# Last three pieces of a block multiplied by token tile, and one more low half on GpSimd

## The edit

In the last chunk of a by-token product, the three last pieces (the second one of the chunk before, and both of the last chunk) are now multiplied for token tile 0 first and then for tile 1, where before only the last two were. The first of the three is counted as multiplied after its matmuls on tile 1. The waits for a chunk's input move into the helper. Separately, the low half of the second piece of the chunk after a norm (g0, g1, z; not layer 0's g0) is made by GpSimd behind its small operations of that norm, where VectorE made it before.

```diff
--- before.py
+++ after.py
@@ -148,12 +148,12 @@
 PIECES = [(kind, j, m) for kind, j in PLAN if kind not in NOT_WEIGHTS for m in range(2)]
 INDEX = {x: n for n, x in enumerate(PIECES)}
 PLAIN = ("w1", "w2", "lru", "rw")
-POOL_LO = [("g0", 0, 0), ("g1", 0, 0), ("z", 0, 0)]
+POOL_LO = [(kind, 0, m) for kind in ("g0", "g1", "z") for m in range(2)]
 SPLIT_AT = {}
 LO_AT = {}
 for _n, _x in enumerate(PIECES * L):
     if _x[0] not in PLAIN:
-        _who = "pool" if _x in POOL_LO else "dve"
+        _who = "pool" if _x in POOL_LO and (_n == 0 or _n // 2) else "dve"
         SPLIT_AT[_n] = len(SPLIT_AT)
         LO_AT[_n] = (_who, sum(w == _who for w, _ in LO_AT.values()))
 SPLITS = list(SPLIT_AT)
@@ -777,24 +777,42 @@
                                    [x[:, 0, 512 * h:512 * (h + 1)] for x in w], first and m == 0, False)
                 last.then_inc(s_piece, 1)
 
-            def by_token(kind, j, src, first, last_chunk):
-                if last_chunk:
-                    return token_last(kind, j, src)
-                for m in range(2):
+            def by_token(kind, j, src, first, n, ready=None):
+                if j == n - 1:
+                    return token_last(kind, j, src, ready)
+                if ready:
+                    ready(j)
+                for m in range(1 if j == n - 2 else 2):
                     token_piece(kind, j, m, src, first)
 
-            def token_last(kind, j, src):
-
-                ws = [take(kind, j, m) for m in range(2)]
-                for t in range(NT):
+            def token_last(kind, j, src, ready):
+
+                pieces = ((j - 1, 1), (j, 0), (j, 1))
+
+                def part(i, w, t, h):
+                    jp, m = pieces[i]
+                    return mm3(banks[4 + 2 * t + h][:, :], [x[:, held(kind, jp) + m, t * P:(t + 1) * P] for x in src],
+                               [x[:, 0, 512 * h:512 * (h + 1)] for x in w], False, i == 2)
+
+                ws = []
+                for i, (jp, m) in enumerate(pieces):
+                    if i == 1 and ready:
+                        ready(j)
+                    ws.append(take(kind, jp, m))
                     for h in range(2):
-                        for m, w in enumerate(ws):
-                            last = mm3(banks[4 + 2 * t + h][:, :], [x[:, held(kind, j) + m, t * P:(t + 1) * P] for x in src],
-                                       [x[:, 0, 512 * h:512 * (h + 1)] for x in w], False, m == 1)
-                            if t == 1 and h == 1:
-                                last.then_inc(s_piece, 1)
-                            elif m == 1:
-                                last.then_inc(s_acc, 1)
+                        last = part(i, ws[i], 0, h)
+                        if i == 2:
+                            last.then_inc(s_acc, 1)
+                for h in range(2):
+                    last = part(0, ws[0], 1, h)
+                last.then_inc(s_piece, 1)
+                for h in range(2):
+                    for i in range(1, 3):
+                        last = part(i, ws[i], 1, h)
+                        if h == 1:
+                            last.then_inc(s_piece, 1)
+                        elif i == 2:
+                            last.then_inc(s_acc, 1)
 
             def ffn(i):
                 for kind, j in ffn_items(i):
@@ -818,8 +836,8 @@
                     else:
                         if j == 0 and (i or layer[0]):
                             pe.wait_ge(*at(s_lny, 3 * NT * i))
-                        pe.wait_ge(*at(s_hl, i * (NF // 2) + j + 1))
-                        by_token(kind, j, hT, j == 0, j == NF // 2 - 1)
+                        by_token(kind, j, hT, j == 0, NF // 2,
+                                 lambda c: pe.wait_ge(*at(s_hl, i * (NF // 2) + c + 1)))
 
             def ln_turn(n, between=None):
 
@@ -1221,8 +1239,7 @@
 
                 pe.wait_ge(*at(s_gnr, 1))
                 for j in range(4):
-                    pe.wait_ge(*at(s_ml, j + 1))
-                    by_token("mix", j, merged_r, j == 0, j == 3)
+                    by_token("mix", j, merged_r, j == 0, 4, lambda c: pe.wait_ge(*at(s_ml, c + 1)))
                 memory_values(2)
                 ln_turn(1)
                 memory_values(3)
@@ -1281,9 +1298,7 @@
                 values(3)
                 project(1, 1)
                 project(2, 0)
-                project(2, 1)
-                pe.wait_ge(*at(s_oe, 4))
-                token_last("wo", 3, oT)
+                token_last("wo", 3, oT, lambda c: pe.wait_ge(*at(s_oe, c + 1)))
                 ln_turn(2)
                 ffn(1)
                 if l + 1 < L:
@@ -2233,11 +2248,14 @@
 
                 final = n == 3 and layer[0] == L - 1
                 if first:
-                    piece_lo(*first)
+                    kind, l = first
+                    piece_lo(kind, 0, 0, l)
                 for t in range(NT):
                     pool.wait_ge(*at(s_lnv, NT * n + t + 1))
                     st.then(tt(rstd[t], vare[t], NEG_HALF, ALU.pow), s_lnr)
                     st.mark(g.tensor_scalar(nbias[t], mv[t][:, 0:1], rstd[t], -1.0, ALU.mult, ALU.mult), s_lnb)
+                if first:
+                    piece_lo(kind, 0, 1, l)
                 pool.wait_ge(*at(s_lnw, 32 * (n + 1)))
                 if final:
                     pool.wait_ge(*at(s_lnxa, NT * n + 1))
@@ -2315,7 +2333,7 @@
                 st.then(tt(c_tmp[1], cr, li, ALU.mult))
                 st.then(tt(o_im, c_tmp[0], c_tmp[1], ALU.subtract), s_c1)
                 hidden_lo(0, 10)
-                ln(0, ("z", ZORD[0], 0))
+                ln(0, ("z", l))
 
                 pool.wait_ge(*at(s_bce, 6))
                 pool.wait_ge(*at(s_rot, 8))
@@ -2327,10 +2345,10 @@
                 pool.wait_ge(*at(s_Nb, 4))
                 st.then(tt(M_, M_, const("eye2").unsqueeze(1).to_broadcast([P, NQ, C]), ALU.add), s_Me)
                 ln(1)
-                ln(2, ("g1", 0, 0))
+                ln(2, ("g1", l))
                 for j in range(NF // 2):
                     hidden_lo(1, j)
-                ln(3, ("g0", 0, 0, l + 1) if l + 1 < L else None)
+                ln(3, ("g0", l + 1) if l + 1 < L else None)
 
 
 # ---- launch: one core; inputs and outputs as the reference has them ----
```

## The program it belongs to

```python
for l in range(DEPTH):
    x = layer_norm(ALPHA * x + 0.5 * swiglu(x, ffn1_wg[l], ffn1_wu[l], ffn1_wd[l]), ln1_g[l], ln1_b[l])
    z = x @ w_in[l]
    ...
    merged = gates[:, :, 0] * y_s5 + gates[:, :, 1] * y_lru + gates[:, :, 2] * y_rw
    x = layer_norm(ALPHA * x + merged @ mix_w_out[l], ln2_g[l], ln2_b[l])
    x = layer_norm(ALPHA * x + cross_attention(x, mem, xa_wq[l], xa_wkv[l], xa_wo[l]), ln3_g[l], ln3_b[l])
    x = layer_norm(ALPHA * x + 0.5 * swiglu(x, ffn2_wg[l], ffn2_wu[l], ffn2_wd[l]), ln4_g[l], ln4_b[l])
```

## The kernel as it stood

| | us |
|---|---|
| median of 3 runs | 1740.98 |
| lowest, highest | 1739.69, 1740.99 |
| the profiled execution, its own time | 1740.02 |
| its span in the trace | 1738.2 |
| TensorE matmuls busy | 1628.9 (94%) |
| VectorE busy | 1106.0 (64%) |
| ScalarE busy | 755.8 (43%) |
| GpSimd busy | 313.6 (18%) |

### One profiled run, no edit

One profiled execution on the slowest core, in us unless ns is written; L12 is line 12 of the kernel. 1 busy time (PEld: TensorE's weight loads), 2 busy tenths in 40 slices (PEclk: granted clock), 3 DMA queues, 4 the chain that ended last, 5 costly groups with the idle time before them and its releaser, 6 DMA issues.

```text
span 1738.2 us, 32951 instructions
## 1 busy us (share of the span) xinstructions
PE 1628.9 (94%) x14300; PEld 1501.5 (86%) x14300; DVE 1106.0 (64%) x1396; ACT 755.8 (43%) x977; POOL 313.6 (18%) x204
## 2 busy tenths in 40 slices
PE   6999989998999998999999999899989998989996
PEld 6989879887889897999889898898888888879995
DVE  4576579767446667544576757797574567584445
ACT  3454443642243544444455445246332434444442
POOL 1033430000000124111151426100000004050102
PEclk9999999999999999999999999999999999999998
DMA  7665635433335535666676565453334355456663
GB/s 221 183 179 174 207 106 143 125 110 93 104 116 186 171 116 158 180 188 184 202 182 184 171 181 175 117 156 117 91 99 125 109 193 155 137 149 189 183 184 119
DMA packets 380776, 267.84 MB, mean 154 GB/s; under 512 B 21116, under 2 KB 361560, under 8 KB 380632
## 3 DMA queue, kind: packets, MB, share of 16 engines
q1 hardware_dynamic: 377784, 255.25, 50.3%
q10 hardware_dynamic: 2848, 10.49, 1.7%
HBM read 264.66 MB, written 1.05 MB: 153 GB/s over the span
## 4 chain that ended last, share of the span: by engine, by line
PE 72%; DVE 19%; ACT 4%; POOL 2%; issue 2%; DMA 1%; SPq 0%; DVEq 0%; POOLq 0%; ACTq 0%
PE bank L710 14%; PE bank L711 13%; PE bank L712 13%; DVE ring_lo L1682 6%; PE banks4to L712 6%; PE banks4to L711 6%; PE banks4to L710 6%; PE bank L723 5%; ACT ring_hi L1298 2%; ACT work L1298 1%; DVE small L1701 1%; DVE x_tok L1696 1%; PE banks4to L1089 1%; DVE xT_lo L1729 1%; PE bank L1253 1%
## 5 line engine op out<-in xcount | busy, mean ns | idle before, releaser
L1682 DVE TENSOR_TENSOR ring_lo<-ring_raw,ring_hi 128x1024 fp32r<-128x1024 f32 x438 | 589.5, 1351 | 402.2 <-ACT ring_hi L1298 389.0
L1298 ACT ACTIVATE ring_hi<-ring_raw 128x1024 fp32r<-128x1024 f32 x444 | 468.3, 1057 | 526.7 <-PE bank L712 305.3
L710 PE MATMUL bank<-xT_hi,ring_hi 128*128 128x256 f32 x2208 | 634.8, 287 | 23.3 <-DVE ring_lo L1682 20.5
L711 PE MATMUL bank<-xT_lo,ring_hi 128*128 128x256 f32 x2208 | 627.3, 284 | 0.0
L712 PE MATMUL bank<-xT_hi,ring_lo 128*128 128x256 f32 x2208 | 627.0, 284 | 0.0
L710 PEld LDWEIGHTS bank<-xT_hi,ring_hi 128*128 128x128 f32 x2208 | 425.9, 193 | 37.1 <-issue 23.1
L711 PEld LDWEIGHTS bank<-xT_lo,ring_hi 128*128 128x128 f32 x2208 | 425.9, 193 | 1.6
L712 PEld LDWEIGHTS bank<-xT_hi,ring_lo 128*128 128x128 f32 x2208 | 426.0, 193 | 0.0
L2268 POOL TENSOR_TENSOR hT_lo<-work,hT_hi 128x512 fp32r<-128x512 f32 x44 | 78.7, 1789 | 511.7 <-ACT hT_hi L1298 511.3
L712 PE MATMUL banks4to<-ring_hi,hT_lo 128*128 128x512 f32 x352 | 140.3, 399 | 0.0
L711 PE MATMUL banks4to<-ring_lo,hT_hi 128*128 128x512 f32 x352 | 140.1, 398 | 0.0
(11 more groups left out here) (308 smaller groups left out, 2153.4 us busy)
## 6 DMA issues: line engine op xcount, KB each, us to landing
ring_raw<-in_w_in_dram SPq DMA_DIRECT2D x100, 512.0 KB, 3.9
ring_raw<-in_ffn_wg_dram SPq DMA_DIRECT2D x88, 512.0 KB, 3.8
ring_raw<-in_ffn_wu_dram SPq DMA_DIRECT2D x88, 512.0 KB, 3.8
ring_raw<-in_ffn_wd_dram SPq DMA_DIRECT2D x88, 512.0 KB, 3.6
ring_raw<-in_xa_wkv_dram SPq DMA_DIRECT2D x32, 512.0 KB, 3.9
ring_raw<-in_s_glu_w_dram SPq DMA_DIRECT2D x16, 512.0 KB, 3.4
ring_raw<-in_mix_w_out_dram SPq DMA_DIRECT2D x16, 512.0 KB, 3.5
ring_raw<-in_xa_wq_dram SPq DMA_DIRECT2D x16, 512.0 KB, 4.0
```

The source lines that it names most:

```text
L710: mm(o, a[0], b[0], start=first, stop=False, **kw)
L711: mm(o, a[0], b[1], start=False, stop=False, **kw)
L1298: return nc.scalar.activation(o, i, func, **kw)
L1682: st.mark(tt(lo_flat(n), raw_flat(n), hi_flat(i), ALU.subtract), s_lo["dve"])
```

## Forecast, written ahead of the run

TensorE, busy 94% of the span, was taken as the bound, so only its waits around the layer norms could pay. Terms +5.6 - 2.5 - 0.7 = +2.4 us gave 1743.5 us, range 1738 to 1750 us.

## On the chip

The kernel now needs 0.64% more time.

The changed kernel takes 1752.05 us (1750.55 to 1752.57) against 1740.99 us before, 11.06 us more: a ratio of 1.0064, with a 95% interval of 1.0047 to 1.0081. Its profiled execution took 1752.57 us; the mean granted clock of TensorE in it was 0.974, against 0.986 before.

The account below looks back on a forecast made before the run.

Parts of the forecast that it names:

- The main cause: Mix norms: later release delays the next split 2.8 us, holding VectorE's residual reads and the norm; +5.6 us over two layers.
- The term that was left out of the sum: Behind a norm: longer idle may lower the granted clock, stretching the range upward; no size given.
- The net gain at five norms: Five norms where GpSimd makes the low half: about 0.5 us gained at each, -2.5 us.
- a delay of 1.4 us of the first transposes: Same five norms: GpSimd's subtraction, 2.8 us later with 1.35 us to spare, delays the first transposes about 1.4 us.
- the saving: Same five norms: VectorE loses a 1.2 us subtraction and TensorE's 1.2 us wait for xT_lo shrinks; taken as 1.9 us.
- The final norm: Last norm, with no following piece to be delayed: -0.7 us.
- The alternative, faster: Mix-norm reads not held, every norm's chain 0.7 us and xT_lo 1 us earlier: 1731 us; chance of faster by over 0.2% 0.15.

## Looking back

### Why the prediction failed

What was measured: the change made the kernel 11.06 us slower, 1752.05 us; the forecast was 1743.5 us (its sum, +2.4 us, gives 1743.4), 1738 to 1750 us. The direction of the forecast sum was right, the size far too small.

**The main cause was named, and its first part sized right.** The kernel lost time mainly because the two norms behind the mix product (the mix norms) started late: they hold 9.7 of the 12.5 us by which the profile got longer. Keeping the third-last piece unreleased for twelve more matmuls delays the split of the next block's first piece by 2.8 us. At the mix norm VectorE makes that piece's low half ahead of its residual reads, in program order, so the whole norm starts late. The forecast was 2.8 us in each layer, 5.6 us. The traces show a step of 2.80 us in layer 0 and 2.82 us in layer 1 in TensorE's lag, the delay of its n-th matmul against the n-th of the kernel before, at the very matmul that waits for the next low half. This is shown by removal: with that one low half moved behind the reads of tile 0, and the new matmul order and the late release kept, the kernel took 1740.05 us, no more than before. With the mix product alone in the old order it took 1743.93 us.

**The term that was left out of the sum is the clock.** The prediction let a lower clock stretch the range and gave it no price. TensorE's wait at the mix norms grew from 1.77 to 4.56 and 4.58 us, and shortly behind it the matmuls are 0.21 us apart instead of 0.12 us: the 1.2 GHz level. In layer 0 this added 1.5 us to the 2.80 us, in layer 1 2.6 us to the 2.82 us. So the mix norms cost 9.7 us in the profile where 5.6 us stood in the sum. The price was to be had beforehand, as an estimate: in the kernel before, the 24 matmuls behind that wait take 2.85 us, and a little later in the same norm of layer 0 its matmuls are 0.21 us apart as well, so those 24 could cost up to as much again.

```profile
608.13 0.41 PE L752 MATMUL bank<-xT_hi,ring_lo 128*128 128x256 f32 x1
608.34 0.41 PE L752 MATMUL bank<-xT_hi,ring_hi 128*128 128x256 f32 x1
```

In the changed kernel the 24 took 4.34 and 5.08 us. The Trainium skill, TensorE: Matmul & The Clock Gate, Part 1: The HAM clock gate, names these two levels and says that the clock falls to the lower one after idle time; the trace agrees on the levels, 0.12 and 0.21 us apart. Over the whole program TensorE was busy 11.5 us longer with the same 14300 matmuls, 1640.4 against 1628.9 us; with the low half moved behind the reads of tile 0 it was busy 1629.4 us.

**The net gain at five norms, -2.5 us, failed in sign.** These are the norms behind the feed-forward and wo products where GpSimd makes the first low half. The prediction set a delay of 1.4 us of the first transposes, behind GpSimd's late first low half, against what VectorE saves, and took the net to be -0.5 us each; so the saving was taken as 1.9 us. The step at the first transposes was right, 1.4 to 1.5 us in TensorE's lag at each. But the five together lost 2.5 us. Timed apart, both terms were mis-sized. With only the second low half moved to GpSimd the kernel took 1737.76 us and gained 3.2 us at these norms, where the forecast implied 9.5 us; with only the new order it took 1754.26 us and lost 5.0 us at them, where it implied 7.0 us. The saving was over-counted: once VectorE's part of xT_lo, the low half of the new input, is early, TensorE waits for GpSimd's part instead (0.4 us at the norm behind layer 0's wo product with the GpSimd move alone). The delay cost less than its step where a later wait took it up: at the same norm, with the order alone, only 0.1 us was left of it, since TensorE's wait of 1.0 us for tile 1 went.

The clock had a share here too. At the norm behind layer 0's wo product, from 673 to 694 us, the granted clock was 0.84 in the changed kernel, where it was 1.00 from 669 to 690 us before. At the one behind layer 1's wo product the changed kernel lost 0.7 us at 0.84, and the same program of that norm gained 0.5 us, as forecast, at 1.00 in the kernel with the low half moved behind the reads of tile 0. How much the clock cost over all five isn't separated.

**The final norm went nearly as forecast.** No piece follows it. The first of tile 0's two halves is finished three matmuls earlier (the second, six), and the norm gained 0.5 us, where 0.7 us was said.

**The alternative, faster, rested on VectorE's reads not being held.** They were held. Where they weren't, with the low half behind tile 0, the kernel came to 1740.05 us and not to the 1731 us that was put on it: the mix norms gained 0.2 and 0.5 us in its profile, and the five other norms with a late split still lost 2.6 us together.

### What to carry to other kernels

Before a buffer is held longer to make one engine's result earlier, look up what waits for its release, and where that work stands in the program order of each engine: here a slot of the ring of split pieces, held 2.8 us longer, delayed the very reads that the change was to bring forward. An operation that waits for a late input belongs behind the work that is ready. And a longer wait of TensorE is to be priced with the slower matmuls that may follow it: here 5.6 us of waiting cost 9.7 us in all. Two changes made in one step should be timed apart: the GpSimd part alone gained 2.7 us, the order alone lost 13.8 us.

### What the runs showed of the hardware

A wait of 4.56 and 4.58 us on TensorE at the two mix norms was followed by matmuls at 1.2 GHz in the changed kernel; a wait of 1.77 us in the same place was followed by matmuls at 2.4 GHz in the kernel before; over the 25 us around layer 1's mix norm the granted clock was 0.83 against 1.00. But the wait alone doesn't set it: with only the second low half moved to GpSimd, the granted clock was also down behind layer 1's mix norm, 0.86 from 1444 to 1469 us, at an unchanged wait of 1.77 us.

GpSimd's added low half, 680.23 to 682.58 at the norm behind layer 0's wo product in the changed kernel, ran beside the first two of VectorE's four reads of the PSUM banks that hold the transposed input, and the four took 1.90 us as they did before. With the GpSimd move alone the low half, 672.38 to 674.74, ran beside all four, and each took 0.54 us, as before. VectorE's subtraction of two SBUF operands took 0.69 us with GpSimd idle and 1.23 us beside GpSimd's own subtraction from 685.62:

```profile
681.75 1.90 DVE L1730 TENSOR_SCALAR xT_hi<-banks4to,param_columns 128x256 fp32r<-128x256 f32 x4 [2.42 <-PE banks4to L845]
...
684.59 0.69 DVE L1744 TENSOR_TENSOR xT_lo<-work,xT_hi 128x512 fp32r<-128x512 f32 x1
...
686.22 1.23 DVE L1744 TENSOR_TENSOR xT_lo<-work,xT_hi 128x512 fp32r<-128x512 f32 x1
```

The Trainium skill, SBUF — State Buffer, Who interferes with whom, says that a VectorE instruction with two SBUF inputs contends with a GpSimd instruction that reads SBUF, and one with at most one SBUF input, apart from its two-port modes, does not; these rows agree with both.
